# A third resident weight block, an 11-row ring and coefficient runs of 4

## What was changed

Block 4 joins the two blocks that stay in SBUF for a layer, so it leaves the stream of `w_ring`. The ring has 11 slots instead of 13. In the first step it takes six weight blocks instead of eight; block 12 comes through `w_ring` in that step too. A run of spread coefficients covers 4 column groups instead of 8, so there are 8 runs for a tile instead of 4, and a half of `spread` has 159 columns for each of four parts instead of 287.

```diff
 WSLOTS = 2
-RES_BLOCKS = [11, 14]
-RING_BLOCKS = [[2, 3, 4, 5], [8, 9, 10, 12]]
+RES_BLOCKS = [4, 11, 14]
+RING_BLOCKS = [[2, 3, 5], [8, 9, 10]]
...
-R = 13
+R = 11
 G = 4
 GROUPS = PICKS // G
 HALF = PICKS // 2
 QUAD = P // G
-RUN = 8
+RUN = 4
 RUNS = QUAD // RUN
 SPREAD = QUAD - 1 + RUN * QUAD
```

## The computation

```python
def hybrid_mixer(h, w_in, ...):
    proj = h @ w_in                      # split into fq fk fv f c_q c_kv k_rope sq sk sv
    ...                                  # forgetting, latent and stick-breaking attention
    return y @ w_out

def peer_ffn(h, w_query, keys1, keys2, u, v):
    q = (xt @ w_query).reshape(t, PEER_HEADS, PEER_QUERY_DIM)
    ...                                  # two top-16 lists, then the best 16 of their 256 sums
    gates = jax.nn.softmax(best, axis=-1)
    act = jnp.einsum('cd,chkd->chk', xi, u[ids])
    a = jax.nn.gelu(act, approximate=False) * g
    return jnp.einsum('chk,chkd->cd', a, v[ids])
```

## The kernel as it stood

| what | value |
|---|---|
| median of 3 runs | 3203.83 us (3203.66 to 3205.5) |
| profiled execution, its own time | 3203.46 us |
| its span | 3201.4 us |
| PE busy | 1776.7 us, 55% |
| DVE busy | 2007.1 us, 63% |
| POOL busy | 1950.8 us, 61% |
| ACT busy | 346.4 us, 11% |
| DMA | 1253.83 MB, mean 392 GB/s |
| gathers' queue | 1073.87 MB, 84.6% of 16 engines |
| weights' and other loads' queue | 178.02 MB, 13.5% |
| mean granted TensorE clock | 0.739 |

### One profiled run, no edit

One profiled execution on the slowest core, in us unless ns is written; L12 is line 12 of the kernel. 1 busy time (PEld: TensorE's weight loads), 2 busy tenths in 40 slices (PEclk: granted clock), 3 DMA queues, 4 the chain that ended last, 5 costly groups with the idle time before them and its releaser, 6 DMA issues.

```text
span 3201.4 us, 30467 instructions
## 1 busy us (share of the span) xinstructions
PE 1776.7 (55%) x10528; PEld 1030.3 (32%) x10528; DVE 2007.1 (63%) x4869; ACT 346.4 (11%) x883; POOL 1950.8 (61%) x2064
## 2 busy tenths in 40 slices
PE   8734488425883378721786227842578337850055
PEld 6623236302452135411253113631236213420011
DVE  1398725885278952889237982488627795199800
ACT  2200110002100031000200012100210003100000
POOL 1046664666656765567655667566665676667775
PEclk8766589757997589955798658976689657975576
DMA  8189999999999999999999999999999999999998
GB/s 333 35 320 400 409 411 405 413 410 409 410 401 412 409 396 413 410 411 410 401 414 407 411 409 406 400 413 411 406 407 410 412 409 384 411 366 410 410 410 342
DMA packets 315479, 1253.83 MB, mean 392 GB/s; under 512 B 35520, under 2 KB 36544, under 8 KB 300480
## 3 DMA queue, kind: packets, MB, share of 16 engines
q0 software_dynamic: 294912, 1073.87, 84.6%
q1 hardware_dynamic: 20416, 178.02, 13.5%
HBM read 1249.66 MB, written 2.10 MB: 391 GB/s over the span
## 4 chain that ended last, share of the span: by engine, by line
DMA 35%; DVE 23%; PE 20%; POOL 15%; issue 6%; ACT 1%; POOLq 0%; SPq 0%; DVEq 0%; ACTq 0%
DMA ring<-in_v_dram,ids_T 18%; DMA ring<-in_u_dram,ids 16%; DVE ring L1337 15%; POOL ring L521 11%; PE acc L762 7%; PE pa L563 6%; POOL ring L509 4%; PE pa L574 3%; PE pb L543 1%; DVE top_i L1250 1%; DVE scr L1254 1%; DVE pos L1250 1%; DVE scr L1287 1%; PE yp L666 1%; DVE best L1247 1%
## 5 line engine op out<-in xcount | busy, mean ns | idle before, releaser
L509 POOL DMA_INDIRECT ring<-in_u_dram,ids x1024 | 965.4, 943 | 631.6 <-DVE dots L1337 218.9
L521 POOL DMA_INDIRECT ring<-in_v_dram,ids_T x1024 | 974.0, 951 | 598.6 <-PE acc L762 318.7
L1337 DVE CUSTOM_DVE_ANT_0 ring<-ring,acc 128x1024 f32<-128x1024 f32 x1024 | 1207.0, 1217 | 72.6 <-DMA ring<-in_u_dram,ids 52.3
L762 PE MATMUL acc<-ring,spread 128*32 128x512 f32 x4096 | 610.5, 723 | 316.0 <-DMA ring<-in_v_dram,ids_T 315.8
L563 PE MATMUL pa<-hT,w_ring 128*128 128x128 f32 x2640 | 332.3, 289 | 21.7 <-DVE scr L1094 14.7
L762 PEld LDWEIGHTS acc<-ring,spread 128*32 128x32 f32 x4096 | 133.1, 121 | 649.0 <-issue 643.1
L563 PEld LDWEIGHTS pa<-hT,w_ring 128*128 128x128 f32 x2640 | 323.1, 204 | 52.6 <-issue 43.2
L574 PE MATMUL pa<-w_ring,hT 128*128 128x384 f32 (+1 forms) x704 | 231.8, 483 | 10.0 <-DMA w_ring<-in_w_blocks_dram 9.3
L543 PE MATMUL pb<-consts,scr 128*128 128x128 f32 (+1 forms) x600 | 129.4, 346 | 190.6 <-DVEq L1143 125.5
L641 PE MATMUL pa<-kT_fox,qT 64*128 64x128 f32 (+3 forms) x96 | 68.5, 815 | 289.7 <-DVE nmax L1159 282.8
L1247 DVE MAX8 top<-scr 128x8 f32<-128x128 f32 x256 | 52.6, 278 | 255.1 <-ACTq L962 254.5
(11 more groups left out here) (148 smaller groups left out, 1715.2 us busy)
## 6 DMA issues: line engine op xcount, KB each, us to landing
w_ring<-in_w_blocks_dram SPq DMA_DIRECT2D x82, 1536.0 KB, 9.3
w_ring<-in_w_blocks_dram SPq DMA_DIRECT2D x22, 1024.0 KB, 8.1
ring<-in_u_dram,ids POOLq DMA_INDIRECT x1024, 13.7
ring<-in_v_dram,ids_T POOLq DMA_INDIRECT x1024, 9.7
ring<-in_w_blocks_dram SPq DMA_DIRECT2D x6, 1536.0 KB, 17.7
w_res<-in_w_blocks_dram SPq DMA_DIRECT2D x4, 1536.0 KB, 14.0
x_all<-in_x_dram SPq DMA_DIRECT2D x4, 512.0 KB, 18.3
ring<-in_w_blocks_dram SPq DMA_DIRECT2D x2, 1024.0 KB, 13.3
```

The lines of the kernel that those rows point to most:

```text
L509: pool.indirect_dma_start(out=ring[:, slot_of(k), :], out_offset=None, in_=u_d, in_offset=bass.IndirectOffsetOnAxis(ap=ids[:, i * G + j:i ...
L521: pool.indirect_dma_start(out=ring[:, slot_of(k), :], out_offset=None, in_=v_d, in_offset=bass.IndirectOffsetOnAxis(ap=ids_T[:, i * G + j: ...
L762: mm = nc.tensor.matmul(acc[j * QUAD:(j + 1) * QUAD, c * 512:c * 512 + 512], spread[:, q % 2, j, first:first + QUAD], ring[:, slot_of(v_no ...
L1337: nc.vector.tensor_tensor_reduce(row, row, acc[:], 1.0, 0.0, ALU.mult, ALU.add, dots[:, i * G + j:i * G + j + 1]).then_inc(s_dot, 1)
```

## Timing with the edit

Change in run time: +0.91%.

The kernel became slower: 3233.03 us (3232.25 to 3237.62) against 3204.66 us before in the same session, ratio 1.0091 with a 95% interval of 1.0078 to 1.0104, or 28 us more.

The account below looks back on a forecast made before the run. The prediction took the DMA transfer to bound the kernel and summed 3204 - 23 (six reads) + 12 (shorter ring) + 1 (coefficient copies) = 3194 us, range 3177 to 3222.

Parts of the forecast that it names:

- What bounds the kernel: In steady state, the DMA transfer itself: engines busy without a break at 405 to 410 GB/s, so bytes are time.
- What keeping the third weight block saves: In the weight stream: block 4 read once per layer, six reads fewer at 3.85 us each, 23 us saved.
- The shorter runs of coefficients: Coefficient copies double in number, but the matmuls wait for rows anyway: 0 to 4 us added, say 1.
- What the shorter ring costs: Row ring, 2 fewer in flight: transfers run dry 2.6 us sooner; 1.5 us in each of eight tiles, 12 us.
- the median time from issue to landing of v: Rows of v in the shorter ring: landing time falls from 9.7 to about 7.1 us, mostly enough.
- The other side: At issuer's waits for v matmuls: engines empty at a tenth of 119, 31 us added, 3225 us; slower by over 0.2% 0.24.

## Looking back

### Why the prediction was wrong

The kernel was said to take 3194 us, 10 less than before; it takes 3233, 28 more. Main cause: the row ring of 11 instead of 13 rows. Made alone, it took the kernel from 3204.6 to 3260.8 us, 56 us more, while the six reads of the third block, left out alone, saved 22 us.

**What bounds the kernel: right.** The DMA transfer was named, at 405 to 410 GB/s in steady state. With those 9.4 MB of weight reads alone left out (the product took another, resident block as its weights) the kernel took 22.1 us less, 23 expected. By the Trainium skill, in DMA: Bandwidth & Descriptors, section Bandwidth, a transfer of 16 MB from HBM to SBUF reaches 425 GB/s. The steady stretches here come near that, 411 GB/s, with the engines' busy share at 1.02 to 1.03.

**What keeping the third weight block saves: right in size.** 23 us by bytes, 22 measured.

**The shorter runs of coefficients: right, and the 1 us put down for them was within the error.** With ScalarE's runs cut from 8 column groups to 4 and nothing else, the kernel took 3202.1 us, ratio 0.9996 (0.9987 to 1.0006), though TensorE waited 47 us instead of 32 for ScalarE's copies. It has time for that while rows are still on their way.

**What the shorter ring costs: wrong by nearly five times.** This is the step that failed: "1.5 us in each of eight tiles, 12 us". It is 56 us, 7 us a tile. The prediction foresaw the median time from issue to landing of v (7.1 us said, 7.2 measured; partly by luck, for it subtracted twice 1.28 us where the two rows took off 1.8 and 0.7) and took it to be "mostly enough". But what a buffer must bridge is not measured by a median. The engines run dry when the stops of GpSimd, which issues the gathers and waits for free slots, singly or one close upon another, outlast what is queued. How many stops stand near that edge was not seen in the kernel before, where little was lost: against the 411 GB/s rate, 25 us in all the stretches in which rows of v are gathered. In one such place the three stops of 8.0, 2.8 and 1.0 us left the rate at 409 to 416 GB/s with 13 rows; with 11, stops of 9.7, 2.8 and 1.0 us brought it down to 298 to 359 for 20 us. Row by row, 12 rows cost 12 us, 11 rows 56 us, 10 rows 141 us. The measured 12 us of one row is what the prediction put down for two.

**Why the loss is not made good.** GpSimd issues a gather each 1.24 us and the engines move one in 1.28 us. So after a stop the gathers keep up with the engines but hardly get ahead of them: in the kernel after, the rate was back at 424 GB/s within 2 us of the end of the 9.7 us stop, and the next stops, short ones, brought it down again. The prediction read the row's 1.28 us but not the issuer's 1.24 beside it. That a faster issuer would win the reserve back is worked out from these two figures; no run changed the pitch.

**Where it lies.** Call a v stretch the time from the first gather of v of a tile to the first gather of u of the next, a u stretch the time from there to the next first gather of v. Over six middle tiles the v stretches grew by 44.9 us in the kernel after (1207.0 to 1251.9), and the u stretches shrank by 20.5 (1082.7 to 1062.2). With the ring of 11 alone they were 1252.4 and 1082.4 us, with the shorter runs alone 1207.2 and 1084.0. The lengths alone mislead, though, for some 5 MB that moved in u stretches before now move in v stretches (with 12 rows the u stretches even became 19 us shorter, though no read was left out). By the rates, the time beyond what the bytes take at 411 GB/s grew, with the ring of 11 alone and over the whole kernel, from 25 to 65 us in the v stretches and from 12 to 28 in the u stretches. So v bears some 40 of the 56 us and u some 16, in the six middle tiles 12 of 13 us in the first 40 us of each u stretch, where GpSimd at first still waits for slots that rows of v hold. TensorE frees v rows four at a time and only between pieces of the next tile's work; VectorE frees u rows one by one in long series. That this difference is why v suffers more is argued from the code and these sums; no run changed the size of a group.

**Not the clock.** TensorE's mean granted clock, as a share of full speed, in three middle v stretches went from 0.90, 0.90 and 0.88 to 0.87, 0.89 and 0.84; with the shorter runs alone it was 0.89, 0.88 and 0.86, and the time was that of the kernel before.

**The other side was named, with its mechanism and not its full size.** The rival, a dry 2.6 us at a tenth more of the 119 stops, gave 3225 us; the kernel took 3233. The stated range ended at 3222, short of the rival's own figure. The ring's 56 us against the 12 put down make 44 us more, as much as 17 such stops.

The parts nearly add up: 3204.6 + 56.3 (the ring of 11 alone) - 22.1 (the six reads alone) - 2.5 (the shorter runs alone, within error) is 3236.3 us, against 3233.0 measured.

One more point at which TensorE sums rows of v, between its longest pieces of other work, won back some 8 us with 11 rows and nothing with 13. So long pieces without a freed row are part of the loss, but not its bulk; how the other 48 us divide over the shorter stops stays open.

### What to carry to other kernels

In a kernel held by transfers, price a slot of the ring by the stops of whoever issues into it, not by the median time to landing: compare the tail of those waits, and waits that follow closely on each other, with the transfer time that is queued when they begin. The price of slots is steeply curved (5, 12, 44 and 84 us from 14 rows down to 10 here), so a ring that just covers its stops is a bad place to take SBUF from: the 22 us that the third block saves are more than one row costs (12) and far less than two (56). Read the rate in GB/s too, stretch by stretch: a busy share of 1.00 or 1.01 of the DMA engines hid the fall from 405 to 395 GB/s. And look whether the issuer is clearly faster than the transfers: here it is not (1.24 against 1.28 us), and a queue that has run low has little with which to fill again. The Trainium skill, in Perfetto Trace Analysis, section Optimization Strategy, says that the same gap repeating on the engine that should be saturated can mean too little SBUF for the next tile; that agrees with the v stretches here, 395 GB/s with 11 rows and 405 with 13, tile after tile.

### What the runs showed of the hardware

- An indirect DMA of 128 rows of 4 KB occupies GpSimd for 0.94 us and the next starts 0.30 us later, a pitch of 1.24 us, while the 16 engines need 1.28 us for its 524 KB at 411 GB/s. Issuer and engines are so nearly matched that the ring's depth decides how much of a stop is bridged.
- The median time from issue to landing of a v row falls with the ring, 11.0, 9.7, 7.9, 7.2 and 6.6 us for 14, 13, 12, 11 and 10 rows: by 1.3 and 1.8 us for the first two rows, near the 1.28 us of a transfer, then by 0.7 and 0.6, which fits a queue that is more often empty at the issue (argued, not counted).
